# Earlier small loads and an earlier q/k normalisation in the first projection of a two-layer diffusion-transformer step

## What was changed

`head_norms` is called behind the copy of group 8 (`2 * NT + 2`) and no longer behind that of group 14 (`4 * NT + 2`). On GpSimd, the ten small loads (gains of the q, k and output norms, gate bias, mLSTM states, attention cache) are issued once both halves of the context tile are scaled and shifted (`first_scaled` at 2) and ahead of the store and the read-back of modulation group 1; before, they stood behind these two and a wait for the tenth projection group. Groups 1, 2 and 3 of the modulation are then stored and finished in one loop behind the small loads.

```diff
@@ copy_projected (VectorE)
                     if l == 0 and g == 2 * NT:
                         head_squares()
-                    if l == 0 and g == 4 * NT + 2:
+                    if l == 0 and g == 2 * NT + 2:
                         head_norms()
                     if l == 0 and (c, t) in ((3, 1), (5, 1)):
                         modulation(c // 2)
@@ GpSimd
             get(early, a["early"], "early_loaded")
 
-            store_ada(0, 1)
-            finish_mod(1)
-            pool.wait_ge(S["proj_done"], 3 * NT + 1)
+            pool.wait_ge(S["first_scaled"], 2)
             gv = a["ab_q_norm"][0]
             get(qkgain[:, 0:A_HEADS, :], gv.unsqueeze(0).unsqueeze(0).to_broadcast([P, A_HEADS, HD]), "small_loaded")
             ...
             get(nst[:, :], a["state_mlstm_n"][0, 0].rearrange("d h e -> e (d h)"), "state_loaded", True)
-            for G in range(2, 4):
+            for G in range(1, 4):
                 store_ada(*divmod(G, 3))
                 finish_mod(G)
```

## The program it belongs to

```python
def ab_mixer(w_in, w_out, q_norm, k_norm, gate_bias, out_norm, h, ctx=None):
    aq, ak, av, bq, bk, bv, bo, bg = jnp.split(h @ w_in, split_idx, axis=-1)
    aq = rms_norm(aq.reshape(b, n, A_HEADS, A_HEAD_DIM), q_norm)      # 8 heads of 64
    ak = rms_norm(ak.reshape(b, n, A_KV_HEADS, A_HEAD_DIM), k_norm)   # 2 heads of 64
    ...
    gates = bg.reshape(b, n, 4, B_HEADS) + gate_bias
    if ctx is None:
        a_out = blocked_attention(aq, ak, av)
        ...
    else:
        ctx_k, ctx_v, c0, n0, m0 = ctx
        aq, ak = axial_rope(aq), axial_rope(ak)
        a_out = blocked_attention(aq, jnp.concatenate([ctx_k, ak], axis=1),
                                  jnp.concatenate([ctx_v, av], axis=1))
    hm, cT, nT, mT = mlstm_bidir(bq, bk, bv, gates, c0, n0, m0)
    b_out = rms_norm(hm, out_norm).astype(h.dtype) * jax.nn.sigmoid(bo.reshape(...))
    out = jnp.concatenate([a_out.reshape(...), b_out.reshape(...)], axis=-1) @ w_out

def adaln_layer(x, cond, g_mix, g_ffn, ada_w, ada_b, mixer, moe_params):
    mod = (jax.nn.silu(cond) @ ada_w + ada_b)[:, None, :]
    sh1, sc1, g1, sh2, sc2, g2 = jnp.split(mod, 6, axis=-1)
    out, state = mixer(rms_norm(x, g_mix) * (1 + sc1) + sh1)
    x = x + g1 * out
    x = x + g2 * hier_moe(rms_norm(x, g_ffn) * (1 + sc2) + sh2, *moe_params)
    return x, state
```

## Baseline

| | |
|---|---|
| median of three runs | 1726.56 us (1722.78 to 1726.93) |
| the profiled execution's own time | 1726.56 us |
| its span in the profile | 1724.7 us |
| TensorE matmul (PE) busy | 1541.3 us, 89% |
| VectorE (DVE) busy | 454.5 us, 26% |
| ScalarE (ACT) busy | 301.4 us, 17% |
| GpSimd (POOL) busy | 145.8 us, 8% |
| mean granted TensorE clock | 0.934 |
| DMA | 521.62 MB, 302 GB/s on average |
| chain that ended last, by engine | PE 84%, DVE 9%, DMA 3%, ACT 2% |

### Its profile

One profiled execution on the slowest core, in us unless ns is written; L12 is line 12 of the kernel. 1 busy time (PEld: TensorE's weight loads), 2 busy tenths in 40 slices (PEclk: granted clock), 3 DMA queues, 4 the chain that ended last, 5 costly groups with the idle time before them and its releaser, 6 DMA issues.

```text
span 1724.7 us, 21413 instructions
## 1 busy us (share of the span) xinstructions
PE 1541.3 (89%) x8379; PEld 728.2 (42%) x8379; DVE 454.5 (26%) x1067; ACT 301.4 (17%) x614; POOL 145.8 (8%) x200
## 2 busy tenths in 40 slices
PE   6999776887999999999948997787999999999991
PEld 4456664443433333333314444544333333333330
DVE  0013574444211111111132024644311111111113
ACT  3100204311111111111121003521111111111112
POOL 1002111100000000000005000010000000000000
PEclk9999886987999999999978998897999999999995
DMA  9899952215999999999969322023699999999982
GB/s 351 303 329 194 383 181 100 78 67 217 419 428 428 427 428 428 427 428 428 427 239 311 118 98 86 1 77 134 248 424 429 427 428 428 429 428 428 427 354 113
DMA packets 82918, 521.62 MB, mean 302 GB/s; under 512 B 10130, under 2 KB 11610, under 8 KB 56240
## 3 DMA queue, kind: packets, MB, share of 16 engines
q1 hardware_dynamic: 69536, 485.58, 68.9%
q0 software_dynamic: 13328, 35.29, 6.7%
HBM read 511.08 MB, written 20.22 MB: 308 GB/s over the span
## 4 chain that ended last, share of the span: by engine, by line
PE 84%; DVE 9%; DMA 3%; ACT 2%; issue 1%; POOL 0%; DVEq 0%; POOLq 0%; ACTq 0%
PE psum L840 25%; PE psum L853 14%; PE psum L528 13%; PE psum L821 10%; PE psum L786 5%; PE psum L846 3%; PE psum L833 2%; PE psum L452 2%; PE psum L827 2%; PE psum L494 1%; PE psum L714 1%; PE psum L701 1%; DVE area_q L1248 1%; PE psum L737 1%; DVE area_m L1248 1%
## 5 line engine op out<-in xcount | busy, mean ns | idle before, releaser
L840 PE MATMUL psum<-ring,area_t 128*64 128x512 f32 x1024 | 449.9, 592 | 1.8 <-issue 0.9
L841 PE MATMUL psum<-ring,area_t 128*64 128x512 f32 x1024 | 450.0, 592 | 0.0
L840 PEld LDWEIGHTS psum<-ring,area_t 128*64 128x64 f32 x1024 | 140.1, 137 | 291.9 <-issue 291.9
L853 PE MATMUL psum<-ring,area_t 128*64 128x512 f32 x1024 | 237.3, 606 | 2.2 <-DVE area_t L1751 2.2
L528 PE MATMUL psum<-ring,area_t 128*128 128x512 f32 (+1 forms) x528 | 220.5, 579 | 0.0
L1722 DVE COPY area_q<-psum 64x512 f32<-64x512 f32 x64 | 44.4, 694 | 567.3 <-PE psum L841 567.2
L821 PE MATMUL psum<-area_h,area_t 128*64 128x512 f32 x768 | 180.5, 606 | 3.0 <-DVE area_t L1736 3.0
L528 PEld LDWEIGHTS psum<-ring,area_t 128*128 128x128 f32 x528 | 100.8, 192 | 116.3 <-issue 114.5
L1933 POOL DMA_INDIRECT pair_rows<-area_q,idx x64 | 62.4, 975 | 933.5 <-ACT area_q L1163 933.5
L841 PEld LDWEIGHTS psum<-ring,area_t 128*64 128x64 f32 x1024 | 140.2, 137 | 0.0
L853 PEld LDWEIGHTS psum<-ring,area_t 128*64 128x64 f32 x1024 | 69.6, 138 | 124.4 <-issue 124.4
(11 more groups left out here) (251 smaller groups left out, 1368.4 us busy)
## 6 DMA issues: line engine op xcount, KB each, us to landing
ring<-in_moe_w SPq DMA_DIRECT2D x192, 2048.0 KB, 14.8
ring<-in_ada_w SPq DMA_DIRECT2D x24, 2048.0 KB, 20.0
ring<-in_na_w_in SPq DMA_DIRECT2D x6, 2048.0 KB, 17.8
ring<-in_ab_w_in SPq DMA_DIRECT2D x5, 2048.0 KB, 18.7
area_m<-mod_ready POOLq DMA_DIRECT2D x6, 1024.0 KB, 9.2
area_q<-pair_rows POOLq DMA_DIRECT2D x6, 1024.0 KB, 7.4
ring<-in_ab_w_out SPq DMA_DIRECT2D x2, 2048.0 KB, 20.1
area_g<-mod_ready POOLq DMA_DIRECT2D x4, 1024.0 KB, 8.8
```

Source lines behind the costliest of these rows:

```text
L840: pe.matmul(banks[2 + u][0:64, :], lhsT, w1[:, k, :], start=(k == 0), stop=(k == KT - 1))
L841: mm = pe.matmul(banks[2 + u][64:128, :], lhsT, w3[:, k, :], start=(k == 0), stop=(k == KT - 1))
L853: mm = pe.matmul(banks[6 + u][64 * j:64 * j + 64, :], hidT[u][:, k, :], w2[:, k, 512 * j:512 * j + 512], start=(k == 0), stop=(k == 3))
```

## A guess before measuring

The prediction took TensorE as the bound where the change acts. Every term, from the normalisation, small loads, weight loads and modulation group, was 0 us, summing to 0 us: 1726 us, range 1721.5 to 1730.5.

## On the chip

Run time went up by 0.62%.

The kernel after took 1732.73 us (median of nine runs, 1730.02 to 1738.37) beside 1723.94 us before (nine runs, 1718.46 to 1728.71). The ratio is 1.0062, with a 95% interval of 1.005 to 1.0076: about 0.6% slower, outside the predicted range. Of the kernel after 33 more executions are on record, with none of the kernel before beside them; the median of all 42 is 1735.5 us, so the nine do not overstate the loss. The profiled execution after took 1736.72 us with a span of 1734.9 us, against 1724.7 us: 10.2 us more. Busy times and instruction counts hardly moved (PE 1542.3 us, DVE 454.4 us); the mean granted clock is 0.932 after 0.934.

A forecast was written before the change was run, and what follows sets the result against it.

The forecast's parts named there:

- The normalisation's move frees nothing and costs nothing: VectorE: 11.8 us of q/k normalisation leaves hidden time behind group 14 for idle time behind group 8; 0 us both ways.
- The gap in the DMA engines' work takes up most of the small loads: DMA engines, 0.26 busy in 52 to 64 us: most of an estimated 16 us of small-load work fits there; 0 us.
- the ring absorbs the rest: Weight loads of 64 to 80 us: the few us of delay left by the small loads are absorbed; 0 us.
- The ring is deep enough, since 130 to 148 us cost nothing: At 130 to 148 us small loads occupy the DMA engines, share 0.90, yet TensorE is busy for all 18.00 us.
- The weight loads around 134 us start up to 14 us earlier, for nothing: Weight loads around 134 us start up to 14 us earlier, but TensorE waits for none of them; 0 us.
- The strongest way to slower: Small loads hold back projection weights at 49 or 61 us; TensorE idles about 8 us, 1734 us; slower had chance 0.09.
- its rival: The slower case at the tokens' projection: held-back weights idle TensorE about 8 us, 1734 us; slower had chance 0.09.

## Review

### Why the prediction was wrong

The prediction said no change, 1726 us; measured were 1732.73 us against 1723.94 us, a ratio of 1.0062 (1.005 to 1.0076).

**The main cause.** Two of the ten small loads, the broadcasts of the q and k gains (1280 copies of two 256-byte rows, 320 KB), were moved to a moment when a projection weight load, that of chunk 1 (the second of six), was under way. They took 17.8 and 18.9 us to land, and from 53 to 69 us the queue of the weights moved only 0.16 MB: that weight load landed at 72.1 us and no longer at 55.4, TensorE stood still for 7.4 us, and then ran the next 48 matmuls in 23.33 us and not 20.87. These 9.9 us are nearly all of the 10.2 us by which the profiled span grew. With these two broadcasts alone issued early, TensorE waited 7.9 us and the kernel took 1733.66 us in one run; with the eight others alone early and the two broadcasts and the normalisation put back, it took 1723.98 us, a ratio of 1.0001 (0.9985 to 1.0016). With 1280 different 256-byte rows read in their place, TensorE waited for no weights there and the kernel took 1718.71 us in one run.

**The normalisation's move frees nothing and costs nothing: right.** The normalisation takes the same 11.8 us of VectorE time behind group 8 (120.75 to 132.55 us), the next VectorE copy still waits 5.04 us for TensorE behind it, and the gate logarithms still wait for ScalarE. With the early loads alone and the normalisation in its old place the kernel took 1734.02 us, a ratio of 1.0068 (1.0047 to 1.0089): the loss is unchanged within its spread.

**The gap in the DMA engines' work takes up most of the small loads, and the ring absorbs the rest, 0 us: this is the step that failed.** The prediction took about 16 us of DMA work for all small loads, and laid it into 52 to 64 us, where the engines had been 0.26 busy. The size was about right, and the low share was true. What was missed is that the loads went out at 49 us, ahead of the gap and on top of chunk 1, and how little time stood between that weight load's landing and its use. In the kernel before, chunk 1 was asked for at 33.63 us and landed at 55.4 us, with three other 2 MB loads ahead of it; TensorE needed it at 64.5 us. That leaves 9.1 us, less than the 16.7 us by which it was held up. The price was 9.9 us and not 0. Nor was the gap spare time: the weights' queue was empty because no ring slot was free, and its next issue, at 61.01 us, waited for TensorE's matmuls.

**The ring is deep enough, since 130 to 148 us cost nothing: wrong as a general statement.** There the same hold-up fell on the last chunk, 1088 KB and not 2 MB, asked for at 134.29 us with nothing queued ahead of it. It landed 24.6 us later, at 158.9 us, and was needed at 162.25 us: it passed with 3.4 us to spare. Without the broadcasts beside it, in the kernel after, the same load lands 5.2 us after its issue, so the hold-up was 19.4 us. At 49 us most of the slack had already gone into waiting behind other loads. With all small loads issued once chunk 1 had landed, the same thing showed again: chunk 1 was in time, but the three weight loads behind it landed late, TensorE waited 10.2 us for them in all, and the kernel took 1735.97 us, a ratio of 1.0076 (1.0056 to 1.0097).

**The weight loads around 134 us start up to 14 us earlier, for nothing: the price was right, the start was not.** The last chunk was asked for at 144.38 us, 10.09 us later than before, as TensorE was. Its start hangs on TensorE freeing a slot; only its landing came sooner, and TensorE had not waited for it before either.

**The strongest way to slower was named and weighted far too low.** It said that the small loads hold back the projection weights under way at 49 us, that TensorE idles about 8 us, and that the time is 1734 us, at a chance of 0.09. It happened with 7.4 us. Its condition could have been worked out from the trace of before: issue 33.63 us, landing 21.8 us later, need at 64.5 us, against a hold-up of some 17 us seen at 130 to 148 us, in which the weights' queue got through almost nothing.

**How two queues share the engines.** The DMA queues of the kernel after in 53 to 69 us (packets, MB, share of the time of 16 engines, 256 us in all):

```profile
q0 software_dynamic: 160, 0.46, 95.1%
q1 hardware_dynamic: 91, 0.16, 3.8%
```

GpSimd's queue (q0), with the two broadcasts and parts of the loads behind them, had 160 packets at 0.951 x 256 / 160 = 1.5 us each, the weights' queue (q1) 91 packets at 0.038 x 256 / 91 = 0.11 us each. The Trainium skill, page "DMA: Bandwidth & Descriptors", section "Queues, rings and completion order", says that a DMA engine takes turns among its queues and changes only between packets. The trace agrees in kind: the queue with quick packets gets no more turns than the one with slow ones, so its bandwidth falls to 0.16 MB in 16 us, although the slow queue itself moves only 0.46 MB.

**After the wait, the clock.** In the kernel after TensorE did nothing in 67 to 70 us, and the granted clock was 0.50, its lower level of 1.2 GHz; in 72 to 75 us, at work again, it was still 0.50, and in 73 to 85 us 0.83 on average. The prediction's 8 us for its rival left this out; it made 7.4 us of waiting into 9.9.

### What to carry to other kernels

Before a load is moved into a gap of the DMA engines, take for each bulk load under way or about to be asked for its landing time and the time of its first use, and compare the difference with the hold-up: an idle queue in a ring with no free slot is no slack. Price a small load by its time from issue to landing and by GB/s, not by its bytes: two 256-byte rows read 1280 times, 320 KB in all, held up a 387 GB/s stream for some 16 us. Such a broadcast belongs where the weights have enough lead. Reading different rows instead cost far less here, 26.4 us from issue to landing for chunk 1 against 37.9, and 21.8 with no small loads beside it.

### What the runs showed of the hardware that I had not expected

- A DMA that reads one 256-byte row again and again is far slower than one that reads as many different rows: 17.8 us against 7.0 us to landing for 1024 pieces behind the same weight load, 2.3 us against 0.22 us for a packet of the two loads. The broadcast of a 2 KB row to 128 partitions, also 256 KB, showed nothing of this: it landed 5.2 us after its issue once the q and k gains were out of its way. Whether the repetition itself does it or some property of those addresses stays open; the different rows came from another tensor.
- In the profiled executions of three of the variants TensorE ran each half of the first chunk (24 matmuls) in 10.54 us at a granted clock of 1.00, and in the others in 12.04 to 12.23 us, with a granted clock of 0.52 to 0.77 in 29.5 to 33 and in 49 to 52 us, behind a wait of the same 1.97 us. The instructions up to there are the same in all kernels; what decides it stayed open. It shifts an execution by 3.5 to 3.7 us, which is a likely part of the spread of the times; over many executions that was not shown.
